# Hybrid attention layer: order of two operand splits in the projection loop, and the output projection's transposes moved from DMA to TensorE

## What was changed

In phase 1, ScalarE's high part of x of tile t + 1 and its high part of z of tile t - 1 are moved from behind the split of the latents of tile t to the head of the pass, ahead of the evacuation of cq; VectorE's low parts move in the same way, ahead of the reciprocal for the latents. In phase 3 the two DMA transposes of a tile become 16 transposes on TensorE into two PSUM banks (those of tile t + 1 stand between the two column halves of tile t) and two ScalarE copies to yT; the parts of y are held once instead of twice, an identity is built by GpSimd, and the loads of y and of the gate are all issued by SyncE, the gate last.

The diff (context and some blank lines are cut; the first call of the function for x, ahead of the loop, is merged in the same way):

```diff
@@ -365,21 +365,18 @@
         def _(act):
-            def x_stat(t, h):
+            def x_hi(t, h):
                 st = stat[:, h, :]
...
                 act.activation(st[:, 1:2], st[:, 0:1], ACT.Sqrt, bias=eps[:, :], scale=1.0 / D).then_inc(s_ax, 1)
-            def x_hi(t, h):
                 act.wait_ge(s_dx, t * 2 + 1)
                 if not zero(t):
                     act.wait_ge(s_xtp, t * 2)
-                act.activation(xh[:, :], xin[:, h, :], ACT.Copy, scale=stat[:, h, 2:3]).then_inc(s_ax, 1)
+                act.activation(xh[:, :], xin[:, h, :], ACT.Copy, scale=st[:, 2:3]).then_inc(s_ax, 1)
@@ -416,7 +413,9 @@
                 if not (last and h == 1):
-                    x_stat(t + 1, 1 - h)
+                    x_hi(t + 1, 1 - h)
+                if not (first and h == 0):
+                    z_hi(t - 1, 1 - h)
                 ls = lstat[:, h, :]
@@ -436,10 +435,6 @@
                 act.activation(lat_hi[:, RQ:], ckv32[:, 0:RKV], ACT.Copy, scale=ls[:, 5:6]).then_inc(s_lat, 1)
-                if not (first and h == 0):
-                    z_hi(t - 1, 1 - h)
-                if not (last and h == 1):
-                    x_hi(t + 1, 1 - h)
                 evac(t, "aq", slice(0, 512), (Rh[:, 0:512], whole))
@@ -533,6 +527,11 @@
                     x_rstd(t + 1, 1 - h)
+                if not (first and h == 0):
+                    z_lo(t - 1, 1 - h)
+                if not (last and h == 1):
+                    x_lo(t + 1, 1 - h)
                 ls = lstat[:, h, :]
@@ -544,10 +543,6 @@
                                          op0=ALU.mult, op1=ALU.subtract).then_inc(s_dlat, 1)
-                if not (first and h == 0):
-                    z_lo(t - 1, 1 - h)
-                if not (last and h == 1):
-                    x_lo(t + 1, 1 - h)
                 dve.wait_ge(s_ltp, t * 2 + 1)
@@ -1179,14 +1174,17 @@
         yg = sb("yg", [P, 2, D])
-        yh = sb("yh", [P, 2, D], F16)
-        yl = sb("yl", [P, 2, D], F16)
+        yh = sb("yh", [P, D], F16)
+        yl = sb("yl", [P, D], F16)
         yT = sb("yT", [P, 2, 2, KT, P], F16)
         res = sb("res", [P, 2, D])
+        eye = sb("eye", [P, P], F16)
+        tp = [ps(f"tp{s}", [P, KT, P], F16) for s in range(2)]
         po = [[ps(f"po{b}{c}", [P, 512]) for c in range(2)] for b in range(2)]
         s_whi = sem("w_hi")
         s_wlo = sem("w_lo")
+        s_eye = sem("eye_ready")
         s_y = [sem("y_loaded0"), sem("y_loaded1")]
@@ -1194,8 +1192,8 @@
         s_yl = sem("y_lo")
-        s_yt = [sem("yT_hi_turned0"), sem("yT_hi_turned1")]
-        s_ytl = [sem("yT_lo_turned0"), sem("yT_lo_turned1")]
+        s_tp = sem("yT_in_psum")
+        s_yt = sem("yT_in_sbuf")
         s_po = sem("out_in_psum")
@@ -1213,44 +1211,41 @@
-        def load_yg(eng, t, h):
-            eng.dma_start(gt[:, h, :], G[t]).then_inc(s_g[h], 16)
-            for g in range(GA):
-                eng.dma_start(ya[:, h, g * 4:g * 4 + 4, :], YA[g].rearrange("h t p d -> t p h d")[t]).then_inc(s_y[h], 16)
-            eng.dma_start(yb[:, h], YB.rearrange("h t p d -> t p h d")[t]).then_inc(s_y[h], 16)
         block = ctx.enter_context(nc.Block())
         @block.sync
         def _(sp):
+            def load_yg(t, h):
+                for g in range(GA):
+                    sp.dma_start(ya[:, h, g * 4:g * 4 + 4, :], YA[g].rearrange("h t p d -> t p h d")[t]).then_inc(s_y[h], 16)
+                sp.dma_start(yb[:, h], YB.rearrange("h t p d -> t p h d")[t]).then_inc(s_y[h], 16)
+                sp.dma_start(gt[:, h, :], G[t]).then_inc(s_g[h], 16)
             for t in range(2):
-                load_yg(sp, t, t)
-            def turn(t, h, free):
-                sp.wait_ge(s_yh, t + 1)
-                if free:
-                    sp.wait_ge(s_po, t * 2 - 2)
-                sp.dma_start_transpose(yT[:, h, 0], yh[:, h, :]).then_inc(s_yt[h], 16)
-                sp.wait_ge(s_yl, t + 1)
-                sp.dma_start_transpose(yT[:, h, 1], yl[:, h, :]).then_inc(s_ytl[h], 16)
-            turn(0, 0, False)
+                load_yg(t, t)
             for t in range(2):
                 sp.dma_start(xr[:, t, :], xt[t]).then_inc(s_x[t], 16)
             def tile(t, h, i, first, last):
-                if not (last and h == 1):
-                    turn(t + 1, 1 - h, not (first and h == 0))
+                if not last:
+                    sp.wait_ge(s_yg, t * 2 + 2)
+                    load_yg(t + 2, h)
                 sp.wait_ge(s_res, t * 2 + 2)
...
                     sp.dma_start(xr[:, h, :], xt[t + 2]).then_inc(s_x[h], 16)
-            for t in range(TILES):
-                tile(t, t % 2, t // 2, t < 2, t >= TILES - 2)
+            loop(sp, tile)
             for h in range(2):
                 sp.wait_ge(s_out[h], PAIRS * 16)
+        @block.gpsimd
+        def _(pool):
+            pool.memset(eye[:, :], 0.0).then_inc(s_eye, 1)
+            pool.wait_ge(s_eye, 1)
+            pool.affine_select(out=eye[:, :], in_=eye[:, :], compare_op=ALU.not_equal, fill=1.0,
+                               base=0, pattern=[[-1, P]], channel_multiplier=1).then_inc(s_eye, 1)
@@ -1272,15 +1267,19 @@
                 act.wait_ge(s_yg, t * 2 + 2)
-                if not first:
-                    act.wait_ge(s_yt[h], i * 16)
-                act.activation(yh[:, h, :], yg[:, h, :], ACT.Copy).then_inc(s_yh, 1)
+                if not (first and h == 0):
+                    act.wait_ge(s_tp, t * 2)
+                act.activation(yh[:, :], yg[:, h, :], ACT.Copy).then_inc(s_yh, 1)
                 if first and h == 0:
...
                     silu(t + 1, 1 - h, i if h == 0 else i + 1, first and h == 0)
-                if not last:
-                    load_yg(act, t + 2, h)
+                for s in range(2):
+                    act.wait_ge(s_tp, t * 2 + s + 1)
+                    if not first:
+                        act.wait_ge(s_po, t * 2 - 2)
+                    act.activation(yT[:, h, s], tp[s][:, :, :], ACT.Copy).then_inc(s_yt, 1)
@@ -1319,9 +1318,9 @@
                 dve.wait_ge(s_yh, t + 1)
-                if not first:
-                    dve.wait_ge(s_ytl[h], i * 16)
-                dve.tensor_tensor(yl[:, h, :], yg[:, h, :], yh[:, h, :], ALU.subtract).then_inc(s_yl, 1)
+                if not (first and h == 0):
+                    dve.wait_ge(s_tp, t * 2)
+                dve.tensor_tensor(yl[:, :], yg[:, h, :], yh[:, :], ALU.subtract).then_inc(s_yl, 1)
                 if first and h == 0:
@@ -1334,9 +1333,17 @@
         def _(pe):
+            def turn(t, first):
+                for s, src in enumerate((yh, yl)):
+                    pe.wait_ge(s_yh if s == 0 else s_yl, t + 1)
+                    if not first:
+                        pe.wait_ge(s_yt, t * 2 - 1 + s)
+                    for k in range(KT):
+                        last = pe.transpose(tp[s][:, k, :], src[:, k * P:(k + 1) * P], eye[:, :])
+                    last.then_inc(s_tp, 1)
             def tile(t, h, i, first, last):
-                pe.wait_ge(s_yt[h], i * 16 + 16)
-                pe.wait_ge(s_ytl[h], i * 16 + 16)
+                pe.wait_ge(s_yt, t * 2 + 2)
                 for c in range(2):
@@ -1349,7 +1356,11 @@
                     mm.then_inc(s_po, 1)
+                    if c == 0 and not (last and h == 1):
+                        turn(t + 1, False)
+            pe.wait_ge(s_eye, 2)
+            turn(0, True)
             loop(pe, tile)
```

More of the change, by code:

```diff
@@ L483, in _ @@
             act.wait_ge(s_eps, 1)
-            x_stat(0, 0)
             x_hi(0, 0)
```

## What the kernel has to compute

```python
def reference(x, norm_in, w_in, a_q_norm, a_k_norm, b_cq_norm, b_ckv_norm, w_uq, w_ukv, b_q_norm, b_k_norm, w_out):
    h = x                                             # (1, 2048, 1024) float32, one layer
    xn = rms_norm(h, norm_in)
    proj = einsum('bsd,dn->bsn', xn, w_in)            # n = 2464
    a_q, a_k, a_v, a_g, b_cq, b_ckv, b_kr, b_g = split(proj)
    q, k = rope(rms_norm(a_q)), rope(rms_norm(a_k))
    y_a = blocked_attention(q, k, a_v)                # 8 heads of 64, 2 kv heads
    qb  = rms_norm(b_cq) @ w_uq                       # 384 -> 4 x 96
    kvb = rms_norm(b_ckv) @ w_ukv                     # 256 -> 4 x (64 + 128)
    qb, kb = rope_last_32(rms_norm(qb)), rope_last_32(rms_norm(concat[k_nope, b_kr]))
    y_b = blocked_attention(qb, kb, vb)               # 4 heads, value width 128
    y = concat([y_a * silu(a_g), y_b * silu(b_g)], axis=-1)
    return h + einsum('bsm,md->bsd', y, w_out)
```

## Where the time went without the edit

| | us |
|---|---|
| time, median of 3 runs (lowest, highest) | 1653.19 (1652.14, 1653.37) |
| the profiled execution's own time | 1652.14 |
| its span | 1650.3 |
| TensorE busy (share of the span) | 1552.2 (94%) |
| VectorE busy | 1182.0 (72%) |
| ScalarE busy | 1057.0 (64%) |
| TensorE busy from 40 to 440 us | 398.46 of 400 |
| TensorE busy from 1500 us to the end | 142.83 of 150.3 |

### Profiler output for the unedited kernel

How to read it: one execution, slowest core, us unless ns; L and a number is a source line. 1 busy time by engine, 2 the same in 40 slices (tenths; PEclk the granted TensorE clock), 3 DMA queues, 4 the chain that set the end, 5 groups by cost and what they waited for, 6 DMA issues and landing times. The chain is left out here.

```text
span 1650.3 us, 37612 instructions
## 1 busy us (share of the span) xinstructions
PE 1552.2 (94%) x13552; PEld 902.0 (55%) x13552; DVE 1182.0 (72%) x1664; ACT 1057.0 (64%) x1378; POOL 564.9 (34%) x476
## 2 busy tenths in 40 slices
PE   5999999999993799999999999999999999949999
PEld 3555555565551356665666566556655665624444
DVE  6665555654644889889988998899889988743332
ACT  8544444444441588888888888888888888841110
POOL 0100000000000356666665666566656666710000
PEclk9999999999996799999999999999999999979999
DMA  8343343343346532433232333323332432179894
GB/s 301 97 115 93 93 129 81 109 118 92 90 101 138 160 65 62 96 70 70 62 81 64 76 75 80 63 67 89 80 63 60 96 80 63 41 185 247 235 237 121
DMA packets 330143, 175.16 MB, mean 106 GB/s; under 512 B 152048, under 2 KB 313328, under 8 KB 330096
## 3 DMA queue, kind: packets, MB, share of 16 engines
q1 hardware_dynamic: 305424, 159.68, 38.4%
q10 hardware_dynamic: 24672, 14.88, 3.6%
HBM read 109.85 MB, written 40.92 MB: 91 GB/s over the span
## 5 line engine op out<-in xcount | busy, mean ns | idle before, releaser
L945 POOL TENSOR_TENSOR p_pl<-p_p,p_ph 128x512 f16<-128x512 f32 x384 | 502.0, 1314 | 783.6 <-ACT p_ph L981 723.8
L996 DVE TENSOR_REDUCE p_part<-p_mx 128x2 f32<-128x1024 f32 x384 | 468.4, 1220 | 86.7 <-PE p_mx L1072 68.8
L972 ACT ACTIVATE p_p<-p_st 128x1024 f32<-128x1024 f32 x384 | 391.3, 1019 | 125.9 <-PE p_st L1104 69.3
L644 PE MATMUL p_ring<-p_w_hi,p_xT 128*128 128x512 f16 (+3 forms) x1536 | 391.0, 340 | 9.3 <-DVE p_w_lo L528 6.1
L981 ACT ACTIVATE p_ph<-p_p 128x1024 f16<-128x1024 f32 x336 | 355.5, 1058 | 18.3
L1024 DVE TENSOR_TENSOR p_pl<-p_p,p_ph 128x512 f16<-128x512 f32 x384 | 325.6, 848 | 10.4 <-ACT p_ph L981 9.4
L644 PE MATMUL p_ring<-p_w_lo,p_xT 128*128 128x512 f16 (+3 forms) x768 | 261.2, 340 | 0.0
L644 PEld LDWEIGHTS p_ring<-p_w_hi,p_xT 128*128 128x128 f16 x1536 | 151.5, 99 | 131.2 <-issue 13.3
L1136 PE MATMUL p_acc<-p_vas,p_ph 128*128 128x129 f16 x2048 | 207.9, 221 | 0.0
L1137 PE MATMUL p_acc<-p_vas,p_pl 128*128 128x65 f16 x2048 | 201.0, 193 | 0.0
L1136 PEld LDWEIGHTS p_acc<-p_vas,p_ph 128*128 128x128 f16 x2048 | 180.7, 97 | 36.4 <-issue 14.3
(11 more groups left out here) (123 smaller groups left out, 1959.6 us busy)
## 6 DMA issues: line engine op xcount, KB each, us to landing
p_vbs<-scratch_vb SPq DMA_DIRECT2D x16, 1028.0 KB, 6.4
p_xin<-in_x SPq DMA_DIRECT2D x16, 512.0 KB, 3.8
scratch_g<-p_g SPq DMA_DIRECT2D x16, 512.0 KB, 2.6
p_kb<-scratch_kb SPq DMA_DIRECT2D x32, 256.0 KB, 5.2
p_xr<-in_x SPq DMA_DIRECT2D x16, 512.0 KB, 4.5
out<-p_res SPq DMA_DIRECT2D x16, 512.0 KB, 3.1
p_gt<-scratch_g ACTq DMA_DIRECT2D x14, 512.0 KB, 4.6
early<-in_w_in SPq DMA_DIRECT2D x6, 1024.0 KB, 7.8
```

The costliest lines, as they stand in the source:

```text
L644: last = pe.matmul(ring_t[:, 0:w], a, b, start=(k == 0 and m == 0), stop=(k == len(steps) - 1 and m == len(terms) - 1))
L945: pool.tensor_tensor(pl[:, s % NP, 1, :], p32[:, s % N32, QB:], ph[:, s % NP, 1, :], ALU.subtract).then_inc(s_lop, 1)
L972: act.activation(p32[:, s % N32, :], st[:, s % 2, :, :].rearrange("p a b -> p (a b)"), ACT.Exp, scale=scale).then_inc(s_exp, 1)
L996: dve.tensor_reduce(part[:, e // MPAIRS % 3, 2 * c:2 * c + 2], mx[:, :, :], AX, ALU.max).then_inc(s_red, 1)
```

## Measured

Run time went up by 1.4%.

| | before | after |
|---|---|---|
| time, median, us | 1653.22 | 1676.45 (1674.85 to 1677.25) |
| ratio, 95% interval | | 1.0141 (1.0124 to 1.0158) |
| span of the profiled execution | 1650.3 | 1672.5 |
| first transposes of the latents in the last pass of phase 1 | 486.32 | 492.35 |
| last matmul of attention starts | 1452.3 | 1458.0 |

Slower by 23 us, where 17 were forecast; the time lies inside the range. Attention itself runs the same in both to within 0.4 us: it begins 6.1 us later and ends 5.7 us later, which phase 1 lost; from its end to the first matmul of the output projection it takes 0.9 us more, and from there to the last matmul 187.7 us in place of 172.1.

The account below looks back on a forecast made before the run. The prediction took TensorE to bound the kernel in both places changed. It added about 9 us for phase 3 and about 9 us for phase 1 to 1653, giving 1671 us; it expected 1670, range 1660 to 1679.

Parts of the forecast that it names:

- 16 transposes a tile add 13.5 us, since TensorE bounds the phase: Phase 3: 16 TensorE transposes take 0.90 us a tile; 15 of the 16 sets stand between matmuls, adding 13.5 us.
- what comes back is small, 3.0 us of waits for DMA transposes: Phase 3: removing the waits for DMA transposes behind the first gives back only 3.0 us.
- the output projection starts about 1 us earlier: Start of phase 3: the 21.47 us ahead of the first matmul shrink by about 1 us.
- a steady pass of the projection loop loses 0.1 to 0.3 us, 2 to 3 us in all: Phase 1: low latents ready about 7.9 us behind L500, TensorE there at 7.8; stall 0.1 to 0.3 us a pass.
- the second pass loses about 4 us and the last about 2: Phase 1: TensorE's distance in the second pass is only 3.9 us, a stall of about 4; the last loses some 2.
- the first pass loses 1.5 us: Phase 1, first pass: by the same sum of when the low latents are ready, it loses some 1.5 us.

## Afterwards

### Why the time was forecast right, and what the sum had wrong

The kernel became slower by 23 us, from 1653.22 to 1676.45, and the forecast was 1670 (1660 to 1679). The direction and the two places were right, but the sum came near in part by luck: it put the projection loop too high and lacked a cost in the output projection.

**Main cause.** The output projection takes about 16 us more, and the new order of the splits in the projection loop 6.7 us (1659.25 us with that order alone, beside 1652.57 for the kernel before). In the output projection there are two costs, and the larger hides the smaller. The 16 transposes that TensorE now does for a tile lengthen its own stream from 10.36 us (48 matmuls, the closest that two output stores came before) to 11.25 us. And the loads of y and of the gate, which moved from ScalarE's queue to SyncE's, close a ring (store, loads, gate landed, silu, gating, residual, next store) of 11.78 us a tile, in which TensorE has no part. The slower of the two sets the pace: with only 2 of 16 transposes left in the changed kernel the time was still 1675.58 us; with the loads alone back on ScalarE's queue it was 1668.31; with both edits 1656.59. So an edit to the transposes alone shows nothing, and only once the loads are back are they worth 11.7 us. From its first to its last matmul the output projection is 15.6 us longer: 13.9 for the transposes and 6.5 for the ring, less about 4.8 that come back, as worked out below.

**Step "16 transposes a tile add 13.5 us, since TensorE bounds the phase": right in size, but not what set the pace.** From the first to the last matmul of the output projection the kernel with the loads put back takes 181.2 us (1480.7 to 1661.9), the one that also leaves out 14 of 16 transposes 169.0 (1483.6 to 1652.6): 12.2 us, or 13.9 for 16. The premise, that TensorE is the bottleneck, holds with the loads put back (busy for 112.53 of 112.53 us in ten tiles), and not in the changed kernel. The busy share does not tell the changed kernel from the one before: 114.23 of 117.82 us (97%) against 104.77 of 108.45 (97%). The chain that ends last does (TensorE 8% of the span before, 2% in the changed kernel), and so does leaving transposes out.

**Step "what comes back is small, 3.0 us of waits for DMA transposes": undersized.** With the loads put back and the 13.9 us for the transposes taken off, the stream would last 167.3 us, against 172.1 before: an estimate of 4.8 us that come back. The list of waits for DMA transposes had 3.0; the pace fits more (10.85 us a tile before, against 10.36 in its tightest tile).

**Step "the output projection starts about 1 us earlier": not borne out.** In the changed kernel's trace it starts 0.9 us later, counted from the end of attention. In the other three kernels with the transposes on TensorE it starts 0.5 us later, 0.5 us later and 0.6 us earlier than before, so the step is worth nothing on average. The gate is now the last of the loads, and the first silu waits for it, while before it had no wait behind its table load. The changed kernel's timeline:
```profile
1470.49 1.06 ACT L1257 ACTIVATE p_sg<-p_gt 128x1024 f32<-128x1024 f32 x1 [2.02 <-DMA p_gt<-scratch_g]
```

**What the sum left out: the move of the loads.** The forecast gave no time to it. It cost some 7 us (6.5 between the first and the last matmul in the traces, 8.1 by the medians, 1676.45 and 1668.31). The waits in SyncE's program would have told: the loads of one tile stand behind the wait for the residual of an earlier one. The Trainium skill, DMA: Bandwidth & Descriptors, section Issuing engines are not separate DMA queues, says that transfers issued from different engines share the same DMA engines, so that spreading them saves only issue time. The trace agrees on the transfers: the packets of all of the kernel's transfers take 38.2% of the DMA engines' time with all these loads on SyncE's queue and 38.1% (35.1 and 3.0 on the two queues) with them back on ScalarE's, and the gate's load takes a median of 4.7 and 4.2 us to land. But the queue also decides what a load stands behind: here the wait for the residual, and then 3.12 us in which SyncE issues the store, the next x and the loads of y ahead of the gate. No run kept the loads on SyncE's queue in another order, so how the cost divides between the two is not shown.

**Step "a steady pass of the projection loop loses 0.1 to 0.3 us, 2 to 3 us in all": too large by ten times.** The low latents were ready 7.74 us behind the reciprocal of x, not 7.9, and TensorE's transposes of them start at 7.84, where it was 7.80 before. Only every second pass is longer, by some 0.04 us, 0.2 us over the loop. There is no margin left: an error of 0.1 us in the estimate made the 2 to 3 us of the sum.

**Step "the second pass loses about 4 us and the last about 2": right.** From its first matmul to its transposes of the latents the second pass takes 18.58 us in place of 14.65, 3.9 more, because VectorE's rotary chain of the first tile ends late there (the reciprocal of x behind it comes 10.6 us after the pass's first matmul, beside 6.7 in a steady pass) and everything for the latents now stands behind it; in the last pass another 2.3 us are added. With these two passes alone put back to the former order, and the output projection as before, the time is 1654.26 us beside 1654.28 for the kernel before (ratio 0.9992 to 1.0011), so they make up the cost of the order.

**Step "the first pass loses 1.5 us": wrong.** TensorE waits longer for akv's weights (3.60 us instead of 1.96), but the second pass begins at 57.25 us instead of 57.64.

Together: phase 1 was put at +9 (its terms as written, 2 to 3, 4, 1.5 and 2, add to 9.5 to 10.5). By the trace it costs 6.0 up to the last pass's transposes (3.9, 0.2 and 2.3, less 0.4), and 6.7 by the time of the kernel with the new order alone. Phase 3 was put at +9 and cost about 16.5. The misses have opposite signs, so that they cancel in part is luck, and the ring of loads, which was not in the sum, makes up most of what phase 3 cost beyond the forecast.

The rule in the Trainium skill, VectorE: DVE Perf Modes, section Rules for kernel authors, is to transpose 128x128 on TensorE where a result in PSUM will do, and on the DMA crossbar otherwise. In this kernel the transposed y has to end in SBUF (two ScalarE copies a tile bring it there), and the measurement favours the DMA: TensorE is the engine that the phase waits for once the loads are put right, 13.9 us of transposes on it buy back some 4.8 us, and with the loads back on ScalarE's queue the kernel still takes 1668.31 us, 9 more than the 1659.25 us with the same new order in phase 1 and the DMA transposes kept.

### What to carry to other kernels

When a change moves a transfer to another queue, read which wait then stands ahead of it, and follow the ring from that wait round to itself: if no instruction of the busiest engine is in it, the ring has a pace of its own, and while it is the slower of the two, shortening the busiest engine's stream changes nothing. The busiest engine's share of busy time need not show it. Work that leaves DMA for the bottleneck engine was paid in full here once the ring was gone, so weigh it against the waits that it really removes. In a software pipeline, compute the margin of the first and the last pass on their own, since a reordering that just fits in the steady pass can cost its whole price there.

### What was not expected of the hardware

That issuing alone weighs so much: the store, the next x and the three loads of y take SyncE 3.12 us of a round of 11.77 (0.37 to 0.52 us each, and the gaps between them), all of it ahead of the gate's load. As expected, back to back a 128x128 transpose of float16 costs TensorE 0.056 us of its stream, though a single row of it lasts 0.219 us: the pace of the stream, and not the length of a row, gave the right term of the sum.
